# A hybrid attention layer on eight cores: column sums from bf16 parts, first loads ahead of the branch, embeddings laid out by the host, keys in pairs

### Which function is being tuned?

```python
h = rmsnorm(x, g_norm)                       # f32 sum over 2048 channels of x*x
qa, ka, va, za, qb, kb, vb, fb, zb, ga, gb = split(h @ w_in)
# MoBA: 8 heads, rotary q and k; each query sees its own block of 256 keys and the 3 best past ones
ya = (moba_attention(rope(qa), rope(ka), va) * silu(za)) @ w_branch_a
# FoX: 8 heads, causal, logits + sums of log sigmoid(fb + b_f)
yb = (fox_attention(qb, kb, vb, logf) * silu(zb)) @ w_branch_b
x = x + (sigmoid(ga) * ya + sigmoid(gb) * yb) @ w_out
pg = sigmoid(rmsnorm(x, g_ple) @ w_ple_gate)
x = x + (p @ w_ple_up) * pg                  # p: 256 embedding values for each token
out = rmsnorm(x, g_final)
```

### What does the change do?

It does seven things. (1) The sum over partitions of the squares is made from three bf16 parts (a value rounded, the rest rounded, and the rest of that), each multiplied by ones in bf16. (2) The loads of parts 0 and 1 of x, and of small constants, are issued ahead of the branch; so is ScalarE's first table load. (3) On odd cores the parts of x lie in three places in place of two, so parts 2 and 3 wait for no earlier norm. (4) The embeddings come transposed from the host (`p_T`, f32 to bf16 on the way), so TensorE's transposes and ScalarE's copies of them are gone. (5) The context keys of heads 8 to 15 are made for two heads at a time, and one load of the rotary table serves both. (6) The last addition of a rotation is done by GpSimd. (7) Stores of outputs and gates stand 2 or 3 steps later in SyncE's queue; loads for the last stage are split otherwise, and partly issued earlier on even cores.

```diff
-        self.x_at = {x: int(odd and x in (2, 4)) for x in self.norms}
+        self.x_at = {x: 0 if x < 2 or not odd else 1 + x % 2 if x < 6 else 2 for x in self.norms}
...
             if kind == "G":
-                self.items.append(("GS", a, t))
+                self.store(("GS", a, t))
...
-        for i in range(8, 16):
+        for i in range(8, 16, 2 if odd else 1):
             for t in (ctx if odd else own):
-                for g in ([("Kc", i, t, 0)] if odd else [("K", i, t, 0), ("Q", i, t, 0)]):
+                for g in ([("Kc", i, t, 0), ("Kc", i + 1, t, 0)] if odd else [("K", i, t, 0), ("Q", i, t, 0)]):
                     self.tab_of[g] = len(self.tabs)
...
-        for i in range(8, 12):
-            for t in self.ctx:
-                self.group(("Kc", i, t, 0))
+        self.turned_keys(8)
+        self.turned_keys(10)
...
+    def turned_keys(self, i):
+
+        for a, t in ((0, 0), (0, 1), (1, 0), (1, 1), (0, 2), (1, 2), (0, 3), (1, 3), (0, 4), (1, 4)):
+            self.group(("Kc", i + a, t, 0))
...
     def turn_tile(self, o):
         self.open_slot(("T", o))
         self.close_slot(("T", o), "v_gt", o + 1)
         self.items.append(("T", o))
+        self.store(("OS", o))
+
+    def store(self, it):
+
+
+        for old in [w for w in self.waiting if w[1][0] == it[0]]:
+            self.waiting.remove(old)
+            self.items.append(old[1])
+        if self.now is None:
+            self.items.append(it)
+        else:
+            self.waiting.append((self.now + (3 if self.odd else 2), it))
...
+    def sync_first(e):
+
+        for x in (0, 1):
+            for k in range(4):
+                load_x(e, sides[0], views[0], x, k)
+            if x == 0:
+                e.dma_start(out=gn[:], in_=g_norm).then_inc(d_gn, 16)
+        for dst, s in ((bfb, b_f), (ident32, c_ident), (tri32, c_tri), (past, c_past), (inv, c_inv)):
+            e.dma_start(out=dst[:], in_=s).then_inc(d_const, 16)
...
@@ tensor_program
-                e.wait_ge(v_acc, 8 * (x + 1))
-                e.matmul(pk[:, 0:w], lhsT=ones32[:], rhs=B.acc[:, 0:w], start=True, stop=True).then_inc(pe_g, 1)
+                e.wait_ge(p_ones, 1)
+                e.wait_ge(v_part, 3 * (x + 1))
+                for part in range(3):
+                    ins = e.matmul(pk[:, 0:w], lhsT=onesb[:], rhs=B.part[part][:, 0:w], start=(part == 0), stop=(part == 2))
+                ins.then_inc(pe_g, 1)
...
-            e.wait_ge(d_pin[t % 2], 16 * (t // 2 + 1))
-            for c in range(2):
-                ins = e.transpose(out=ps[6][:, c * 128:(c + 1) * 128], in_=pin[t % 2][:, c * 128:(c + 1) * 128], identity=ident32[:])
-            ins.then_inc(pe_h2T, 1)
...
@@ vector_program
+                    e.wait_ge(v_acc, 8 * t + 8)
+                    for part in range(3):
+                        e.tensor_copy(out=B.part[part][:, 0:w], in_=B.acc[:, 0:w]).then_inc(v_part, 1)
+                        e.wait_ge(v_part, 3 * t + part + 1)
+                        if part < 2:
+                            step(e.tensor_tensor(out=B.acc[:, 0:w], in0=B.acc[:, 0:w], in1=B.part[part][:, 0:w],
+                                                 op=ALU.subtract))
...
@@ gpsimd_program (the same lines left VectorE's rotate)
+            elif kind == "R" and it[2] == 2:
...
+                e.wait_ge(v_rp, 4 * r + 3)
+                e.tensor_tensor(out=dst, in0=B.t1[:, 0:w], in1=B.t2[:, 0:w], op=ALU.add).then_inc(v_rp, 1)
...
+        def embeddings(t):
+            e.dma_start(out=pT[t % 2], in_=p_T[P.c0 + t]).then_inc(d_pin[t % 2], 16)
```

More of the change, by code:

```diff
@@ L36 @@
 OUT_CHUNKS = 19
+XST0 = 98304
 AHEAD = 3
@@ L116, in __init__ @@
         self.turning = []
+        self.waiting, self.now = [], None
         self.roots = [(0, 1), (0, 1)] + [(0, 2)] * (self.no - 2) + [(1, 2), (1, 2)]
@@ L137, in memory @@
             at = put(no * 4096, [("KT0", nk * 256), ("V0", nk * 258 + 2), ("Q0", q), ("ZS0", q)])
[L138 to L139 removed]
+            m["XST"] = XST0
+            m["SQ"] = XST0 + 32768
+            assert XST0 >= at
             at = put(at, [("KT1", nk * 256), ("V1", nk * 258 + 2), ("Q1", q), ("ZS1", q), ("CROW", 6144), ("P", 6144),
@@ L360, in plan @@
         self.tab_next = 0
-        for i in range(8, 16):
+        for i in range(8, 16, 2 if odd else 1):
             for t in (ctx if odd else own):
-                for g in ([("Kc", i, t, 0)] if odd else [("K", i, t, 0), ("Q", i, t, 0)]):
+                for g in ([("Kc", i, t, 0), ("Kc", i + 1, t, 0)] if odd else [("K", i, t, 0), ("Q", i, t, 0)]):
                     self.tab_of[g] = len(self.tabs)
                 self.tabs.append(t)
-        self.tab_left = [1 if odd else 2] * len(self.tabs)
+        self.tab_left = [2] * len(self.tabs)
         self.tab_end = [None] * len(self.tabs)
@@ L555, in before_odd @@
                 self.turn_sums()
-        for i in range(12, 16):
-            for t in self.ctx:
-                self.group(("Kc", i, t, 0))
+        self.turned_keys(12)
+        self.turned_keys(14)
+    def turned_keys(self, i):
+        for a, t in ((0, 0), (0, 1), (1, 0), (1, 1), (0, 2), (1, 2), (0, 3), (1, 3), (0, 4), (1, 4)):
+            self.group(("Kc", i + a, t, 0))
     def windows(self, shares):
@@ L692, in windows @@
                 add(("PV", n))
+                self.now = n
+                for old in [w for w in self.waiting if w[0] <= n]:
+                    self.waiting.remove(old)
+                    add(old[1])
+                if not self.odd and i == 15 and k == per // 4:
+                    add(("LG",))
+                if not self.odd and i == 6 and k == per // 2:
+                    self.load_tab()
                 if kt == TILES[t][0] + TILES[t][1] - 1:
@@ L701, in windows @@
         assert [o for _d, o in turn_due] == [len(self.qtiles) - 1]
+        for w in self.waiting:
+            add(w[1])
+        self.waiting, self.now = [], None
     def turn_tile(self, o):
@@ L814, in build_program @@
     d_xb = [sem("d_xb%d" % i) for i in range(4)]
+    d_xc = [sem("d_xc%d" % i) for i in range(4)]
     d_xh = [sem("d_xh%d" % i) for i in range(4)]
@@ L834, in build_program @@
     d_gfin = sem("d_gfin")
-    d_gtl = [sem("d_gtl%d" % i) for i in range(2)]
+    d_gtl = [sem("d_gtl%d" % i) for i in range(3)]
     d_sgl = [sem("d_sgl%d" % i) for i in range(2)]
@@ L847, in build_program @@
     p_set = sem("p_set")
+    p_ones = sem("p_ones")
+    v_part = sem("v_part")
     p_win = sem("p_win")
@@ L920, in build_program @@
     sig = [bf_at(194560 + 1024 * i, 512) for i in range(2)]
-    pT = bf_at(196608, 256).rearrange("p (c t) -> p c t", t=128)
+    pT = [bf_at(151552 + 512 * i, 256).rearrange("p (c t) -> p c t", t=128) for i in range(2)]
     junk2 = bf_at(205392, 512)
@@ L930, in __init__ @@
             m, no, nk = P.m, P.no, P.nk
-            self.xst = [[f32_at(m[name] + 8192 * i, 2048) for i in range(4)] for name in ("XST", "XST2")]
+            self.xst = [[f32_at(m[name] + 8192 * i, 2048) for i in range(4)] for name in ("XST0", "XST2", "XST")]
             self.x_at = P.x_at
             self.acc = f32_at(m["SQ"], 1024)
+            self.part = [bf_at(m["SQ"] + 4096 + 1024 * i, 512) for i in range(3)]
             self.sqb = [f32_at(m["SQ"] + 4096 * (1 + i), 1024) for i in range(2)]
@@ L1012, in stores_done, with load_x @@
         e.wait_ge(pair[1], 16 * (n // 2))
+    def load_x(e, P, B, x, k):
+        t, c, n = NORM[x]
+        w = n * 128
+        at = (P.chunk(t) + c) * 128 * D
+        src = x_T[at:at + D * w].rearrange("(p c w) -> p c w", p=128, w=w)
+        e.dma_start(out=B.x_quarter(x, k).rearrange("p (c w) -> p c w", w=w),
+                    in_=src[:, 4 * k:4 * k + 4, :]).then_inc(x_sem(P, x)[k], 16)
+    def sync_first(e):
[6 more added lines that the diff above has]
+            e.dma_start(out=dst[:], in_=s).then_inc(d_const, 16)
     def sync_program(e, P, B):
@@ L1038, in sync_program @@
                 _k, x, k = it
[L1039 to L1042, removed]
+                if x < 2:
+                    continue
                 if x == 2 and k == 0 and P.odd:
@@ L1046, in sync_program @@
                     e.wait_ge(v_xn, NCH * P.x_after[x] + 4 * (k + 1))
[L1047 to L1053, removed]
+                load_x(e, P, B, x, k)
             elif kind == "VS":
@@ L1166, in sync_program @@
                 e.wait_ge(pe_PV, len(P.steps))
+                if P.odd:
+                    gates(0)
+                    gates(1)
+            elif kind == "LG":
+                e.wait_ge(pe_PV, 15 * len(P.steps) // 16)
+                e.wait_ge(v_gt, 15 * nt)
+                stores_done(e, d_gt, 12 * nt)
+                e.dma_start(out=B.GTr[:, 0:4, :], in_=GT_s[:, 0:4, 0:no * 128]).then_inc(d_gtl[0], 16)
+                e.wait_ge(pe_g, P.wv_end[-1])
                 gates(0)
@@ L1219, in sync_program @@
         tokens(1)
-        if not P.odd:
-            embedding_gates(0)
-        embedding_gates(1)
+        embedding_gates(0)
```

(56 more changed lines are left out.)

71 lines of the change are left out of this document (20 added, 51 removed).

### Where does the old version spend its time?

How to read it: one execution, slowest core, us unless ns; L and a number is a source line. 1 busy time by engine, 2 the same in 40 slices (tenths; PEclk the granted TensorE clock), 3 DMA queues, 4 the chain that set the end, 5 groups by cost and what they waited for, 6 DMA issues and landing times.

```text
span 2980.4 us, 65580 instructions; the slowest of 8 cores (2960.6 to 2980.4 us)
## 1 busy us (share of the span) xinstructions
PE 2865.6 (96%) x19508; PEld 1624.4 (55%) x19508; DVE 1662.6 (56%) x3602; ACT 1400.1 (47%) x2614; POOL 331.2 (11%) x453
## 2 busy tenths in 40 slices
PE   5999999999999999999899999999999999999997
PEld 2444444445666666665566656665666555444443
DVE  5735444336767667777876676576574244333332
ACT  3433211015777677777566655555556300134343
POOL 0000000000000110000000000100101133222222
PEclk9999999999999999999999999999999999999998
DMA  7465555564424542444255466456556677722221
GB/s 213 165 184 151 119 136 146 146 147 109 91 51 88 119 86 59 91 90 101 65 124 131 103 123 136 103 127 135 118 123 125 190 219 206 272 75 90 96 76 75
DMA packets 213556, 372.87 MB, mean 125 GB/s; under 512 B 44096, under 2 KB 158912, under 8 KB 204992
## 3 DMA queue, kind: packets, MB, share of 16 engines
q1 hardware_dynamic: 159696, 261.52, 28.9%
q0 software_dynamic: 24560, 93.43, 18.7%
q10 hardware_dynamic: 28960, 13.63, 1.7%
HBM read 391.04 MB, written 97.12 MB: 164 GB/s over the span
## 4 chain that ended last, share of the span: by engine, by line
PE 86%; DMA 5%; DVE 5%; issue 2%; ACT 1%; DVEq 0%; POOL 0%; SPq 0%; ACTq 0%; POOLq 0%
PE ps L1310 33%; PE ps L1307 14%; PE ps L1356 10%; PE ps L1335 9%; PE ps L1457 6%; PE ps L1407 6%; PE ps L1416 6%; DMA arena<-MK_s 3%; DVE arena L1729 1%; DMA arena<-TB_s 1%; DMA SG_s<-arena 1%; DVE arena L1743 1%; PE ps L1465 1%; DVE arena L1842 1%; DVE arena L1822 1%
## 5 line engine op out<-in xcount | busy, mean ns | idle before, releaser
L1310 PE MATMUL ps<-arena 128*128 128x384 bf16 (+1 forms) x6400 | 1425.2, 347 | 11.3 <-DVE arena L1700 3.7
L1310 PEld LDWEIGHTS ps<-arena 128*128 128x128 bf16 x6400 | 624.9, 98 | 422.3 <-issue 28.3
L1591 ACT ACTIVATE arena<-arena 128x384 bf16<-128x384 f32 (+3 forms) x880 | 534.3, 620 | 233.7 <-DVE arena L1822 203.5
L1356 PE MATMUL ps<-arena 128*128 128x129 bf16 x5408 | 597.6, 221 | 35.4 <-DVE arena L1842 20.3
L1356 PEld LDWEIGHTS ps<-arena 128*128 128x128 bf16 x5408 | 441.1, 98 | 340.1 <-issue 73.1
L1595 ACT ACTIVATE arena<-ps 128x384 bf16<-128x384 f32 (+3 forms) x880 | 438.2, 498 | 342.7 <-PE ps L1335 340.6
L1335 PE MATMUL ps<-arena 128*128 128x384 bf16 (+3 forms) x1760 | 582.4, 331 | 2.7 <-DVE arena L1822 2.3
L1822 DVE TENSOR_TENSOR arena<-ps,arena 128x384 f32<-128x384 f32 (+3 forms) x880 | 490.4, 565 | 165.8 <-PE ps L1335 157.2
L1307 PE MATMUL ps<-arena 128*128 128x512 bf16 x2048 | 495.8, 383 | 14.5 <-DVE arena L1743 6.4
L1842 DVE TENSOR_TENSOR arena<-arena 128x384 bf16<-128x384 bf16 (+2 forms) x832 | 298.8, 367 | 228.5 <-ACT arena L1595 209.1
L1307 PEld LDWEIGHTS ps<-arena 128*128 128x128 bf16 x2048 | 200.8, 99 | 219.8 <-issue 30.8
(11 more groups left out here) (115 smaller groups left out, 1717.2 us busy)
## 6 DMA issues: line engine op xcount, KB each, us to landing
arena<-w_main POOLq DMA_DIRECT2D x96, 512.0 KB, 6.5
arena<-MK_s SPq DMA_DIRECT2D x80, 384.0 KB, 5.6
arena<-V_s SPq DMA_DIRECT2D x16, 1032.0 KB, 5.3
arena<-w_v POOLq DMA_DIRECT2D x32, 512.0 KB, 10.6
arena<-x_T SPq DMA_DIRECT2D x16, 1024.0 KB, 8.2
arena<-TB_s SPq DMA_DIRECT2D x32, 512.0 KB, 4.6
arena<-SG_s SPq DMA_DIRECT2D x16, 832.0 KB, 7.5
arena<-x_tok SPq DMA_DIRECT2D x13, 1024.0 KB, 5.0
```

The lines of the kernel that those rows point to most:

```text
L1310: ins = e.matmul(pk[:, 0:w], lhsT=B.wk[P.wk[gk, a] % 3][:, c, :], rhs=B.hT[t][:, c, :], start=(c == 0), stop=(c == NCH - 1))
L1356: ins = e.matmul(ps[3 + j // 2][:, col:col + 129], lhsT=B.PT[n % 6][:, j * 128:(j + 1) * 128], rhs=B.V[par][:, kt, :], start=(kt == 0 and ...
L1591: e.activation(out=B.PT[n % 6][:, c_lo:w], in_=B.Sp[n % 3][:, c_lo:w], func=AF.Exp, bias=B.ccol[:, i, kt:kt + 1], scale=1.0).then_inc(a_P, 1)
```

### What were the times without the change?

| what | value |
|---|---|
| time, median of 3 runs (range) | 2987.39 us (2983.0 to 3123.28) |
| the profiled execution's own time | 2982.01 us |
| its span on the slowest core (core 7, odd) | 2980.4 us |
| spans of even cores / of odd cores | 2960.6 to 2969.1 / 2974.4 to 2980.4 us |
| TensorE (PE) busy, core 7 | 2865.6 us, 96% |
| VectorE (DVE) / ScalarE (ACT) / GpSimd (POOL) busy | 1662.6 / 1400.1 / 331.2 us |
| a 128x512 f32 addition on GpSimd, last stage | 1.27 us |
| chain that ended last | PE 86%, DMA 5%, DVE 5%, issue 2%, ACT 1% |

### What was predicted before the run?

TensorE was taken as the bound, busy 2865.6 of 2980.4 us in the slowest core. Gains of about 26 us less 8 for the split's chain gave minus 18: 2969 us, 2945 to 2990 in 8 of 10 cases.

### Did it help?

Run time went up by 1.1%.

The changed kernel is slower: 3015.2 us (median of 4 runs) against 2986.1 us, ratio 1.011 with the 95% interval 1.009 to 1.014. The profiled execution took 3026.8 us. Its slowest core is core 5, an odd one, and it is not typical: its granted clock was 0.98 on average. So I read core 1, whose span went from 2975.9 to 3004.3 us, 28.4 us, as much as the medians did. It is the odd core that lost least in this execution. The odd cores all became slower (by 28 to 51 us in the profiled execution), the even ones lie at 2945 to 2977 us.

A forecast was written before the change was run, and what follows sets the result against it.

The forecast's parts named there:

- bf16 products and the longer chain: Norm sums: bf16 products about 6.6 us in place of 10.8, minus 4; the split's longer VectorE chain, plus 8.
- all the rest: Gains forecast from transposes, early first loads, room for x's fourth part, paired keys, and additions leaving VectorE with deferred stores.
- the additions' leaving VectorE: Turned keys' and queries' additions leave VectorE; with deferred stores and earlier mask loads, minus 5 where TensorE waited 20.3 us for masking.
- in four norms TensorE waited on exactly this chain: Split adds 2 to 3 us per norm; exposed in four norms where TensorE waited 26.7 us: plus 8, elsewhere nothing.
- the way to slower: 104 additions on GpSimd behind weight loads and casts; if 0.8 us of each reached TensorE, about 3055 us.
- The early loads: Start of the kernel: first loads, issued 2.62 us into the span, could go some 2 us earlier.
- The place of its own for the fourth part of x: Norm of tile 2: ScalarE's 5.8 us wait can vanish, minus 5 if that norm limits TensorE there.
- The transposes: 26 transposes of embeddings leave TensorE: 5.0 us and 1.7 us of waiting won.
- pairs and later stores: Paired keys halve table loads, minus 4; deferred stores let mask loads go earlier, minus 5 together with additions leaving VectorE.
- the odd cores stay the slowest: Even cores end 9 to 20 us ahead and lose 38 transposes too, so odd cores should stay slowest.

### Why was the prediction wrong?

I forecast 2969 us (2945 to 2990), a gain of 18; the change costs 29 us. **The main cause is the split of the sum into three bf16 parts, which lengthens the chain in front of every norm.** Alone on the kernel before it costs 27 to 28 us (ratio 1.0095, 1.008 to 1.011), and taken out of the changed kernel it gives 22 to 25 us back (1.011 to 1.003). The second cause, which in the changed kernel is as large, is the addition of turned keys and queries on GpSimd: put back on VectorE it takes 21.8 us off the odd cores' median span; alone on the kernel before it costs 10.3 us.

Set against the forecast, in the odd cores' median span, which is less at the mercy of one late core than the time is:

| part of the change | forecast, us | measured, us |
|---|---|---|
| split: bf16 products and the longer chain | +4 (-4 and +8) | +19.0 in the changed kernel, +23.7 there with the additions back on VectorE, +23.4 on the kernel before |
| additions on GpSimd | nothing in the sum | +21.8 in the changed kernel, +26.5 there with the f32 sum back, +10.3 on the kernel before |
| all the rest | -22 | -16.0 |
| the change | -18 | +29.5 |

The -22 holds 5 us for the additions' leaving VectorE and for the later stores together.

**The step that failed: "in four norms TensorE waited on exactly this chain; there the addition is exposed: plus 8. Behind other products it costs nothing."** The split adds three copies and two subtractions on VectorE ahead of each of the ten norms' products; I charged that for four norms and nothing for the other six. The size for one norm was right: 2 to 3 us forecast, 2.2 us (256 wide) and 3.2 us (512 wide) measured. The count was wrong. TensorE's wait for these products was recorded 5 times before on core 1 and is 10 times with the split; by the start of the seventh product the kernel with the split alone is 15.0 us behind on core 1 (198.06 to 213.08 us) and 17.5 us on core 5, and by the last 16 to 19 us on the four odd cores. I took "no wait recorded" for "slack left". The absence of a wait shows only that the chain was not the last to arrive; in the start-up x's loads, squares, additions, sum and scaling of one part follow each other on the same buffers and on one VectorE, so each part's delay is the next one's later start as well. The chain of waits of the changed kernel on core 1, first 320 us, shows it:

```profile
by line: PE ps L1351 24.4%; PE ps L1348 23.3%; DVE arena L1747 10.9%; DMA arena<-x_T 8.0%; issue 4.7%; DVE arena L1768 3.8%; DVE arena L1757 3.7%; DVE arena L1754 3.6%; DMA KT_s<-arena 3.3%; ACT arena L1540 3.3%; PE ps L1312 3.1%; PE ps L13
```

The subtractions (L1757) and copies (L1754) of the split are 7.3% of 320 us, 23 us of the path: as much as VectorE's busy time up to the last norm grew (158.3 to 181.3 us), so all of it lies on that chain. What they buy TensorE is 2.3 us of busy time (11.0 to 8.7), not the 4 I forecast: three products of 512 columns took 0.81 us in one norm, but 1.44 us behind the wait of 7.55 us. The forecast also held no charge for TensorE's clock, which fell further in the start-up of the changed kernel: from 100 to 150 us it was granted 1.00 before, and 0.93 on core 1 and 0.82 on core 3 after. In the 50 us ahead of that TensorE was busy 38.3 us on core 1 (41.6 before) and 36.2 us on core 3 (43.5 before).

**The additions on GpSimd stood in the text as the way to slower, and not in the sum: that is the second step that failed.** The price named there, 0.8 us for each of 104 additions (which makes 3052 us, not the 3055 written), was too high: 22 to 26 us are 0.21 to 0.25 us each. Nothing at all was too low. Here is the mechanism, timeline of the changed kernel, core 1, among the turned keys:

```profile
435.73 0.69 DVE L1729 TENSOR_TENSOR arena<-ps,arena 128x512 f32<-128x512 f32 x1 [19.44 <-DMA arena<-TB_s]
436.45 0.69 DVE L1731 TENSOR_TENSOR arena<-ps,arena 64x512 f32<-64x512 f32 x1
437.17 0.69 DVE L1732 TENSOR_TENSOR arena<-ps,arena 64x512 f32<-64x512 f32 x1
438.01 1.26 POOL L2092 TENSOR_TENSOR arena<-arena 128x512 bf16<-128x512 f32 x1 [15.47 <-DVE arena L1732]
...
439.37 0.69 DVE L1729 TENSOR_TENSOR arena<-ps,arena 128x512 f32<-128x512 f32 x1 [1.51 <-POOL arena L2092]
...
465.62 0.57 POOL L2049 DMA_DIRECT2D arena<-w_main  x1
...
471.83 13.54 PE L1351 MATMUL ps<-arena 128*128 128x512 bf16 x52 [12.28 <-DMA arena<-w_main]
```

And with the sum in f32 and the additions on VectorE, all else as changed, core 1:

```profile
419.86 0.69 DVE L1726 TENSOR_TENSOR arena<-ps,arena 128x512 f32<-128x512 f32 x1 [20.26 <-DMA arena<-TB_s]
420.58 0.69 DVE L1728 TENSOR_TENSOR arena<-ps,arena 64x512 f32<-64x512 f32 x1
421.31 0.68 DVE L1729 TENSOR_TENSOR arena<-ps,arena 64x512 f32<-64x512 f32 x1
422.09 0.69 DVE L1743 TENSOR_TENSOR arena<-arena 128x512 bf16<-128x512 f32 x1
...
422.89 0.69 DVE L1726 TENSOR_TENSOR arena<-ps,arena 128x512 f32<-128x512 f32 x1
...
433.90 0.53 POOL L2053 DMA_DIRECT2D arena<-w_main  x1 [28.05 <-PE ps L1348]
```

In both, VectorE stands some 20 us for the first table and keys pile up in PSUM. Then one key of 512 takes 3.03 us on VectorE alone (419.86 to 422.89) and 3.64 us with the addition on GpSimd (435.73 to 439.37), because two temporaries tie each key to the one before. TensorE makes such a key in 3.5 us (32 products in 7.07 us are two keys), so the first catches up and the second falls further behind. GpSimd's queue also issues the weight loads, in order: with the additions in it the load goes out at 465.6 us, behind those of all the keys piled up, and TensorE stands 12.3 us; without them GpSimd waits for TensorE alone and the load leaves 14.0 us after the start of the first turned key, not 29.9. On core 1 the stretch behind the last norm is 21.7 us longer with the additions on GpSimd than without them (415.4 and 393.7 us, the split kept in both): 16.8 us are TensorE's two waits for such loads, and 4.9 us are longer busy time, at a granted clock of 0.98 for the stretch in place of 1.00. The Trainium skill, page "GPSIMD Engine Reference", section "Engine selection", puts an addition of two tensors on GpSimd at about twice VectorE's time; the trace agrees, 1.26 us against 0.69. In the changed kernel the larger part of the cost is what the additions hold up in their queue. On the kernel before, TensorE waited for no weight load behind them, and they cost 10.3 us. There VectorE still waits for a table between most keys, as each key loads its own, so fewer keys pile up; that this is why they cost less there is argued, as no run separates the pairs from the rest.

**The early loads were forecast to start some 2 us sooner, as a gain, and cost 1 to 2 us.** They are issued 1.5 us sooner, and the first product comes later. Starts of the changed kernel, and of the one with f32 sum, additions on VectorE and the loads in the branch, core 1:

```profile
1.08 1.81 SPq L1051 DMA_DIRECT2D arena<-x_T  x4
1.50 1.28 ACT L2133 ACT_TABLE_LOAD   x1 [1.50 <-POOL ones L2137]
...
6.86 1.28 ACT L1540 ACT_TABLE_LOAD   x1 [3.87 <-DMA arena<-x_T]
...
13.56 1.15 ACT L1540 ACTIVATE arena<-arena 128x512 f32<-128x512 f32 x2 [1.15 <-DMA arena<-x_T]
```

```profile
2.65 1.81 SPq L1051 DMA_DIRECT2D arena<-x_T  x4
2.91 1.28 ACT L1525 ACT_TABLE_LOAD   x1 [2.91 <-POOL ones L2044]
...
7.18 2.67 ACT L1542 ACTIVATE arena<-arena 128x512 f32<-128x512 f32 x4 [2.78 <-DMA arena<-x_T]
```

The table load ahead of the branch is repeated inside it, behind the wait for x, and costs 1.28 us there. With f32 sum and additions on VectorE that is the whole delay on core 1: its first square starts at 8.53 us with the early loads and at 7.18 us without, its first product at 15.93 and 14.60 us, and ScalarE waits for no later quarter of x. The Trainium skill, "ScalarE activation tables: per-element evaluation and per-set limits", section "Table sets in the compiler and the runtime", says that the back end places table loads per block; the trace agrees. The loads themselves won nothing: ScalarE had its first quarter of x at 6.86 us and 7.24 us with the early issue, at 7.18 us without it. And in the changed kernel the last quarters arrive at 13.6 us, where in the other kernel ScalarE has had them all without a wait by then. Before, even cores issued their first load about 3 us after the odd ones (5.55 and 6.10 us into the spans of cores 0 and 2); now all issue at 1.1 us. That they get in each other's way fits, but no run took one of them away.

**The place of its own for the fourth part of x (forecast: 5 us) gave nothing.** I read the wait for its load as a wait for room. With f32 sum, additions on VectorE and the loads in the branch, it is issued at 69.61 us on core 1 (before 68.47) and ScalarE waits 6.05 us for it (before 6.06): in SyncE's queue it stands behind the stores of the context keys, and these set it.

**The transposes (forecast: 6.7 us) were worth 1.5 us at most.** I took their busy time and the wait before the first of them. Before, core 1, one token tile:

```profile
2703.74 0.38 PE L1436 MATMUL ps<-ident,arena 128*128 128x128 f32 x2
2703.96 1.06 PE L1443 MATMUL ps<-identb,arena 128*128 128x128 bf16 x16
2704.86 3.62 PE L1416 MATMUL ps<-arena 128*128 128x512 bf16 x16
```

Two of them hold the next instruction up by 0.22 us, not by 2 times 0.27. With f32 sum and additions on VectorE, all else as changed, the 12 tiles of 128 tokens after the first (from the last products of the embeddings in the first tile to those in the last) took 356.2 us on core 1 in place of 357.7, and 358.1, 358.2 and 358.5 us on cores 3, 5 and 7 in place of 358.6, 357.7 and 357.7. The wait of 1.7 us before the first transposes became one of 1.4 us before the transposes that stay.

**Right in direction: pairs and later stores.** With f32 sum, additions on VectorE and the loads in the branch, the stretch from the last norm to the windows is 10.9 us shorter than before on core 1 (forecast 4, for the table loads of the pairs); TensorE's 9.5 us of idle time in it are gone. The windows are 4.8 to 8.1 us shorter on the four odd cores (forecast 5), but only in part by the path I named: TensorE's wait for the masking step fell from 15.4 to 14.4 us on core 1, from 15.8 to 10.3 us on core 5 and from 20.3 to 16.2 us on core 7. No run took the pairs or the later stores out alone, so that these gains are theirs is argued. The two runs of this kernel lie 14 to 23 us below before's median on the same chip. That the odd cores stay the slowest also held.

### What carries over to other kernels?

Instructions added to a serial start-up chain cost at every stage that the chain feeds, also where the trace shows no wait of TensorE at its end (here 2.2 to 3.2 us in each of ten norms, 16 to 19 us in all): read how late each stage's product starts, not only where someone waited. Before work moves to an idle engine, list what else that engine's queue issues, above all loads of weights, and compare the time of one turn of the loop through both engines with the pace of the engine that feeds it. Price an operation that leaves TensorE by the distance between starts, not by its busy time.

### What did the runs show of the hardware?

- A table load of ScalarE ahead of a branch did not count inside it: 1.28 us at 1.50 us and again at 6.86 us, behind the wait for data.
- A 128x512 copy from f32 to bf16 on VectorE took 0.43 us, a 128x512 f32 addition 0.69 us, the same addition with bf16 output on GpSimd 1.26 us.
- Two f32 transposes of 128x128 show 0.27 us each and 0.38 us of busy time together, but moved the next start by 0.22 us.
- Issuing the first loads 1.5 us earlier on all cores did not make them land earlier: ScalarE had the first quarter at 6.86 and 7.24 us, against 7.18 us.
- With 128x512 additions on GpSimd, VectorE's masking step (the smaller of two bf16 tiles, in heads 8 to 15) became slower, 368 to 416 ns in the mean of 832, in each of the three kernels that have them there (368 ns or less in the other five), while its f32 operations kept their time (566 and 565 ns for the 880 at the score products). That is 35 us of VectorE's busy time, over half of the 64.1 us that the additions had taken there; the windows did not become longer by it (1644.2 us before, 1640.8 us with the additions alone). Core 1, kernel before, and the same with the additions on GpSimd:

```profile
L1842 DVE TENSOR_TENSOR arena<-arena 128x384 bf16<-128x384 bf16 (+2 forms) x832 | 299.9, 368 | 221.7 <-ACT arena L1595 208.9 <-DMA arena<-MK_s 8.1 <-issue 0.5
```

```profile
L1830 DVE TENSOR_TENSOR arena<-arena 128x384 bf16<-128x384 bf16 (+2 forms) x832 | 335.3, 416 | 213.7 <-ACT arena L1595 201.1 <-DMA arena<-MK_s 8.5 <-issue 0.3
```

- 16 products of TensorE in a row, with no wait between them, took 4.38 us in place of 3.62 in the last 125 us of one core, where the granted clock was 0.78.
